# Dense blocks routed ahead of gathered blocks, and one-hot cells built inside the prompt loop

### Which function is being tuned?

```python
q = (hf @ w_q).reshape(T, PEER_HEADS, 2, PEER_DQ // 2)
s = jnp.einsum('thpd,hpkd->thpk', q, sub_keys)
v1, i1 = lax.top_k(s[:, :, 0], PEER_TOPK)
v2, i2 = lax.top_k(s[:, :, 1], PEER_TOPK)
cand = (v1[..., :, None] + v2[..., None, :])           # 16 x 16 pairs
cidx = (i1[..., :, None] * N_KEYS + i2[..., None, :])
top_s, pos = lax.top_k(cand, PEER_TOPK)
idx = jnp.take_along_axis(cidx, pos, axis=-1)          # 128 experts a token
gates = jax.nn.softmax(top_s, axis=-1)
# for each block of 128 tokens:
u = jnp.take(u_tab, ib, axis=0)
a = jax.nn.gelu(jnp.einsum('td,tkd->tk', xb, u))
ve = jnp.take(v_tab, ib, axis=0)
out = jnp.einsum('tk,tkd->td', gb * a, ve)
```

### What was edited?

- The prompt loop has 17 steps. The queries and scores of two head halves are computed in each of steps 0 to 7. Steps 2 to 9 route the dense blocks alone, in four slices of two heads and two blocks; steps 10 to 16 build the cells, 9 or 10 groups of 4 tokens in each.
- A group's one-hot rows are made by two VectorE operations on 128x512, one for each half of the key, where there were eight on 128x128. ScalarE multiplies the gate in, token by token.
- The stage of its own that built the cells is gone, and with it its 64 gathered rows. The first three dense pairs and pairs 4 to 18 route the gathered blocks (four slices of five pieces, whose scores wait in the area of `X`); pairs 4 to 18 take 3 row steps each, and pairs 19 to 63 take 5 or 6.
- `X` is written to HBM ahead of the prompt loop and read back at pair 32. The end of the prompt block moves to pairs 50 and 51.
- Tiles of the first pair are loaded during the last steps of the prompt loop.

The diff, cut to its core:

```diff
@@ -50,6 +50,10 @@
 NCHUNK = ND * P // TCHUNK
 NPAIR = NKEYS // 2
 GSPAN = 8
+STEPS = NKEYS // 8 + 1
+CELL_STEP = 10
+EXPERT_PAIR = (3, 9, 14, 19)
+PROMPT_PAIR = 50
...
-
-        T_PEER = T_LAT + len(lat_order)
+        T_PEER = T_LAT
+
+
+        def step_heads(s):
+
+            return range(2 * s, 2 * s + 2) if s < NQ // 2 else ()
+
+        def step_cells(s):
+
+            n = STEPS - CELL_STEP
+            i = s - CELL_STEP
+            return range(NPAIR * i // n, NPAIR * (i + 1) // n) if i >= 0 else ()
+
+        def step_slices(s):
+
+            j, half = (s - 2) // 2, s % 2
+            return [(j, k) for k in ((2, 3, 4) if half else (0, 1))] if 2 <= s < 10 else []
+
+        def pair_slices(p):
+
+            if p < 3:
+                return [(0, k) for k in ((0, 1), (2, 3), (4,))[p]]
+            j, k = (p + 1) // 5, (p + 1) % 5
+            return [(j, k)] if 1 <= j < 4 else []
...
 
-        BUILD_ROWS = [(g, g + 1) for g in range(NPAIR)]
-        left = ROWS + TOPK - NPAIR
-        DENSE_ROWS = [(NPAIR + left * p // NPAIR, NPAIR + left * (p + 1) // NPAIR) for p in range(NPAIR)]
+        def row_place(n):
+
+            c = n // TOPK
+            return c % 2, c // 2 * TOPK + n % TOPK
+
+        def row_share(p):
+
+            early = 3 * (min(p, 19) - 4)
+            if p <= 4:
+                return 0
+            return early + (ROWS + TOPK - 45) * max(p - 19, 0) // (NPAIR - 19)
+
+        DENSE_ROWS = [(row_share(p), row_share(p + 1)) for p in range(NPAIR)]
 
 
...
-            sp.wait_ge(s["pair_ready"], PH)
-            sp.wait_ge(s["pu_used"], P)
-            sp.wait_ge(s["pv_used"], P)
-            load_utile(2)
-            load_vtile(2)
             for c in range(NCHUNK):
                 sp.wait_ge(s["stage_filled"], (c + 1) * (TCHUNK // 4))
                 sp.dma_start(io["cells"][c], stage[c % 2].rearrange("p i t -> p (i t)")).then_inc(stage_stored[c % 2], 16)
+                if c == NCHUNK - 2:
+                    sp.wait_ge(s["pu_used"], P)
+                    load_utile(0)
+                    sp.wait_ge(s["pv_used"], P)
+                    load_vtile(0)
             sp.wait_ge(stage_stored[0], 16 * (NCHUNK // 2))
-            load_utile(0)
-            load_vtile(0)
-            sp.wait_ge(stage_stored[1], 16 * (NCHUNK // 2))
             load_utile(1)
             load_vtile(1)
+            sp.wait_ge(stage_stored[1], 16 * (NCHUNK // 2))
             load_gtile(0)
+            load_utile(2)
+            load_vtile(2)
             load_gtile(1)
             for p in range(NPAIR):
...
                     load_vtile(p + 3)
+                if p == NPAIR // 2:
+                    sp.wait_ge(s["gates_ready"], 5)
+                    sp.dma_start(XF, io["x1"]).then_inc(s["x_back"], 16)
+                    for c in range(2):
+                        sp.dma_start(gt2[c], io["mod_scratch"][c:c + 1, 5 * D:6 * D].to_broadcast([P, D])).then_inc(s["mod3_loaded"], 16)
...
 
+            for b in range(NB):
+                g.wait_ge(s["x1_ready"], b + 1)
+                g.dma_start(io["x1"][:, b * D:(b + 1) * D], X[:, b, :]).then_inc(s["x_spilled"], 16)
...
 
-            g.wait_ge(s["pair_ready"], PH)
-            g.wait_ge(s["pu_used"], P)
             for what, n in row_steps(0, ROWS + TOPK):
                 rows = urow if what == "dot" else vrow
+                if what == "dot" and n % (2 * TOPK * 2) == 0:
+                    g.wait_ge(s["topk_done"], 5 + n // (4 * TOPK))
                 if n >= RSLOTS:
                     g.wait_ge(s["urow_used"] if what == "dot" else s["vrow_used"], n - RSLOTS + 1)
-                at = IDX[:, n // P, n % P // TOPK, n % TOPK:n % TOPK + 1]
+                b, at = row_place(n)
                 g.indirect_dma_start(out=rows[n % RSLOTS], out_offset=None, in_=io["peer_u" if what == "dot" else "peer_v"],
...
+
+            def queries_out(i):
+                act.wait_ge(s["q_filled"], i + 1)
+                if i >= 2:
+                    act.wait_ge(s["s_filled"], i - 1)
+                A.copy(qTl[i % 2], bank[4 + i % 2][:, :]).then_inc(s["q_read"], 1)
+
+            def scores_out(i):
+                j, hh, half = i // 4, i // 2 % 2, i % 2
+                if i % 4 == 0 and j >= 2:
+                    act.wait_ge(s["topk_done"], j - 1)
+                act.wait_ge(s["s_filled"], i + 1)
+                ps = bank[6 + i % 2][:, :].rearrange("p (b n) -> p b n", b=NL)
+                A.copy(scg[:, j, :, hh, half, :], ps[:, 0:NG, :])
+                A.copy(sc[j % 2][:, :, hh, half, :], ps[:, NG:NL, :]).then_inc(s["s_read"], 1)
...
+            def hot_scaled(g):
+                act.wait_ge(s["match_ready"], g + 1)
+                for t in range(4 * g, 4 * g + 4):
+                    h = hot2[g % 2][:, t % 4, :]
+                    A.activation(h, h, ACT.Copy, scale=keyT[2][:, t:t + 1]).then_inc(s["hot_ready"], 1)
...
+                    if cells and k == PSTEP // 2:
+                        prompt_gelu(st)
+                    if st >= 1:
+                        n = (st - 1) * PSTEP + k
+                        if k == 0:
+                            act.wait_ge(s["pwgt_ready"], st)
+                        if n >= DSLOTS:
+                            act.wait_ge(s["pv_used"], n - DSLOTS + 1)
+                        A.activation(diag[n % DSLOTS], ident[:, :], ACT.Copy, scale=pwgt[:, n:n + 1]).then_inc(s["pdiag_ready"], 1)
+                    if heads and k % 4 == 1:
+                        scores_out(heads[k // 4])
+                    if heads and k % 4 == 3 and heads[k // 4] + 1 < NQ:
+                        queries_out(heads[k // 4] + 1)
+                    for g in cells[len(cells) * k // PSTEP:len(cells) * (k + 1) // PSTEP]:
+                        hot_scaled(g)
+                        if g:
+                            cells_out(g - 1)
+                if st == 2:
+                    prompt_exp(1)
+                if not cells:
+                    prompt_gelu(st)
+            cells_out(NPAIR - 1)
...
+            def dense_slice(j, k):
+
+                S = sc[j % 2].rearrange("p b h a n -> p (b h) a n")
+                cols = slice(32 * j, 32 * j + 32)
+                if k == 0:
+                    dve.wait_ge(s["s_read"], 4 * j + 4)
+                if k < 4:
+                    route(route_p, S, k, keyb[0][:, :, cols])
+                else:
+                    pick(route_p, 1, keyb[1][:, :, cols])
+                    dve.sem_inc(s["topk_done"], 1)
+                    shift_gates(route_p, GATED[:, :, cols].rearrange("p b (h k) -> p b h k", h=2), "pair_ready")
+                    dve.wait_ge(s["pair_ready"], j + 1)
+
+            def row_slice(j, k):
+
+                S = scg[:, j].rearrange("p b h a n -> p (b h) a n")
+                cols = slice(32 * j, 32 * j + 32)
+                sel = [x.rearrange("p (b n) -> p b n", b=NG) for x in route_g["sel"]]
+                if k < 4:
+                    route(route_g, S, k, sel[0])
+                else:
+                    experts(route_g, sel, IDX[:, :, cols], "topk_done")
+                    shift_gates(route_g, GATEG[:, :, cols].rearrange("p b (h k) -> p b h k", h=2), "pair_ready")
+                    dve.wait_ge(s["pair_ready"], 5 + j)
+
+            def hot_group(g):
+
+                if g >= 2:
+                    dve.wait_ge(s["cell_filled"], 4 * (g - 1))
+                keys = [k[:, 4 * g:4 * g + 4].unsqueeze(2).to_broadcast([P, 4, P]) for k in keyT[0:2]]
+                numbers = iota[:, :].unsqueeze(1).to_broadcast([P, 4, P])
+                V.tensor_tensor(hot1[g % 2], numbers, keys[0], ALU.is_equal)
+                V.tensor_tensor(hot2[g % 2], numbers, keys[1], ALU.is_equal).then_inc(s["match_ready"], 1)
...
+
+            for st in range(STEPS):
+                slices, cells = step_slices(st), list(step_cells(st))
+                if st == CELL_STEP:
+                    dve.wait_ge(s["exp_done"], 1)
+                    normalize(route_p, GATED.rearrange("p b (h k) -> p b h k", h=PH), 1)
+                if st < NQ:
+                    prompt_dots(st, range(0, 3))
+                if st >= 2:
+                    prompt_sum(st - 2)
+                if st == CELL_STEP:
+                    dve.wait_ge(s["key_ready"], 2)
+                if st == 0:
+                    best_eight(*pairs(route_p))
+                for j, k in slices[:1]:
+                    dense_slice(j, k)
+                for g in cells[:len(cells) // 2]:
+                    hot_group(g)
+                if st < NQ:
+                    prompt_dots(st, range(3, 6))
+                if st == 0:
+                    next_eight(*pairs(route_p))
+                    prompt_experts(1)
...
+                for g in cells[len(cells) // 2:]:
+                    hot_group(g)
+            prompt_sum(NQ - 1)
+            dve.wait_ge(s["psum_ready"], 2 * NQ)
 
...
-            dve.wait_ge(s["key_ready"], 2)
-            for g in range(NPAIR):
```

(223 more changed lines are left out.)

210 lines of the change are left out of this document (61 added, 149 removed).

### Where does the old version spend its time?

The page is one execution under the profiler, slowest core; times in us unless marked ns, Lnnn a source line. Parts: engine busy times, 40 slices in busy tenths (PEclk is TensorE's granted clock), DMA queues, the critical chain, the costliest instruction groups (busy, mean ns, idle before and its releaser), DMA issues.

```text
span 2368.6 us, 19625 instructions
## 1 busy us (share of the span) xinstructions
PE 2014.6 (85%) x6686; PEld 1194.8 (50%) x6686; DVE 1501.3 (63%) x3321; ACT 278.0 (12%) x604; POOL 941.6 (40%) x811
## 2 busy tenths in 40 slices
PE   4999898667887988989565558899999999999996
PEld 2445653223743434434354446566666666666663
DVE  1322523764258999999899994646655566655555
ACT  3101222101112211111121110000000000000000
POOL 1000000001003777777356664545555555555530
PEclk7999998888998999999755558999999999999998
DMA  8345111004515999999688889999999999999983
GB/s 307 111 142 206 65 36 36 0 0 146 194 45 188 361 344 378 331 340 326 226 306 324 309 302 366 408 382 408 408 408 408 409 394 408 408 409 408 402 318 131
DMA packets 192754, 657.25 MB, mean 277 GB/s; under 512 B 16143, under 2 KB 32730, under 8 KB 183120
## 3 DMA queue, kind: packets, MB, share of 16 engines
q0 software_dynamic: 114672, 418.94, 47.3%
q1 hardware_dynamic: 77984, 237.06, 26.3%
HBM read 635.97 MB, written 19.97 MB: 277 GB/s over the span
## 4 chain that ended last, share of the span: by engine, by line
PE 37%; DVE 28%; DMA 9%; issue 2%; ACT 1%; SPq 0%; DVEq 0%; ACTq 0%; PEldq 0%
PE bank L1915 16%; PE bank L1929 15%; DMA W<-in_peer_ut 8%; PE bank L1566 4%; DVE RA L1404 4%; DVE RA L1477 3%; DVE HA L1525 3%; DVE TA L1494 2%; DVE W L1404 2%; DVE HA L1524 2%; DVE TA L1311 1%; DVE TA L1322 1%; DVE DA L1314 1%; PE bank L1820 1%; DVE TA L1308 1%
## 5 line engine op out<-in xcount | busy, mean ns | idle before, releaser
L700 POOL DMA_INDIRECT RA<-in_peer_u,RA x256 | 380.0, 1484 | 431.0 <-DVE sml L1477 376.5
L1915 PE MATMUL bank<-RA,W 128*128 128x256 f32 x2048 | 462.3, 385 | 34.4 <-DMA W<-in_peer_ut 34.2
L1915 PEld LDWEIGHTS bank<-RA,W 128*128 128x128 f32 x2048 | 393.7, 193 | 121.3 <-DMA W<-in_peer_ut 34.5
L1929 PE MATMUL bank<-W,HA 128*128 128x512 f32 x1024 | 449.6, 592 | 0.0
L1494 DVE SCALAR_TENSOR_TENSOR TA<-RA,row_gates,TA 128x1024 f32<-128x1024 f32 x254 | 326.9, 1287 | 1.7
L1477 DVE CUSTOM_DVE_ANT_0 RA<-RA,HA 128x1024 f32<-128x1024 f32 x256 | 311.4, 1216 | 0.1
L1929 PEld LDWEIGHTS bank<-W,HA 128*128 128x128 f32 x1024 | 194.6, 190 | 218.5 <-issue 215.3
L700 POOL DMA_INDIRECT RA<-in_peer_v,RA x256 | 249.6, 975 | 118.9 <-issue 76.8
L1903 PE MATMUL bank<-HA 128*128 128x128 f32 x512 | 138.7, 452 | 116.3 <-DVE HA L1525 116.3
L1903 PEld LDWEIGHTS bank<-HA 128*128 128x128 f32 x512 | 119.8, 311 | 135.2 <-DVE HA L1525 126.9
L681 POOL DMA_INDIRECT RA<-in_peer_u,RA x86 | 106.6, 1239 | 202.8 <-DVE RA L1358 121.5
(11 more groups left out here) (295 smaller groups left out, 2225.7 us busy)
## 6 DMA issues: line engine op xcount, KB each, us to landing
W<-in_peer_ut SPq DMA_DIRECT2D x64, 1024.0 KB, 12.4
W<-in_peer_v SPq DMA_DIRECT2D x64, 1024.0 KB, 9.0
W<-in_w_ada SPq DMA_DIRECT2D x12, 2048.0 KB, 12.6
W<-in_peer_wq SPq DMA_DIRECT2D x8, 2048.0 KB, 10.9
cells<-W SPq DMA_DIRECT2D x8, 2048.0 KB, 9.4
W<-in_w_in SPq DMA_DIRECT2D x7, 2048.0 KB, 8.0
W<-in_w_out SPq DMA_DIRECT2D x4, 2048.0 KB, 8.5
DA<-cells SPq DMA_DIRECT2D x8, 1024.0 KB, 20.2
```

What stands on the lines that cost most here:

```text
L700: g.indirect_dma_start(out=rows[n % RSLOTS], out_offset=None, in_=io["peer_u" if what == "dot" else "peer_v"], in_offset=bass.IndirectOffs ...
L1915: ins = MM(ps[:, a * ND * P:(a + 1) * ND * P], utile[p % 3][:, a, k, :], h2T[:, k, 1 + NG:NB, :], start=(k == 0), stop=(k == KD - 1))
L1929: ins = MM(bank[2 * b + j][:, :], act_w[p % 2][:, a, b * P:(b + 1) * P], vtile[p % 3][:, a, j * 512:(j + 1) * 512], start=(p == 0 and a == ...
```

### How fast was the old version?

| what | value |
| --- | --- |
| time, median of 3 runs | 2369.53 us (2368.2 to 2371.32) |
| profiled execution: its time, its span | 2370.44 us, 2368.6 us |
| busy: PE, VectorE (DVE), GpSimd (POOL), ScalarE (ACT) | 85%, 63%, 40%, 12% |
| moved by DMA | 657.25 MB, mean 277 GB/s |
| of it gathers (software_dynamic queue, all copies of GpSimd) | 418.94 MB |
| of it tiles and weights (hardware_dynamic queue) | 237.06 MB |

### What was predicted before the run?

VectorE was taken to bound the prompt loop and cells, TensorE the first 19 pairs, DMA at 406 GB/s the others. 210 us saved before the pairs minus 173 returned gave 37 less: 2333 us, between 2300 and 2385.

### What happened to the run time?

Run time stayed within half a per cent, down by 0.17%.

The changed kernel takes 2366.2 us (median of 20 runs, 2363.95 to 2373.32). The kernel before took 2370.63 us beside it (20 runs). The ratio is 0.9983, interval 0.9976 to 0.999: faster by 4.4 us, or 0.17%, where 37 us, or 1.6%, were forecast. The profiled executions differ by 1 us (spans of 2368.6 and 2367.6 us); positions in time are read from the profiled execution of each kernel.

The account below looks back on a forecast made before the run.

Parts of the forecast that it names:

- The shape of the sum: Whole kernel: 210 us less before the pairs, 173 us back in the pairs and end, 37 us less in sum.
- Coming back: Pairs and end: 1110 us where the old kernel took 937, so 173 us of the saving return.
- The late pairs: The other 45 pairs, after the first 19: gathers, tiles and `X` make 328 MB, 808 us at 406 GB/s.
- The routing of the gathered blocks: Pairs 0 to 18: about 28 us a slice on VectorE, fitting because their rows leave it half idle.
- the pace of the loop's first steps: Prompt loop, VectorE setting the pace: 21 us for step 1 without routing, then eight steps of 26 us each.
- Step 1: Prompt loop, the step without routing: expected to take 21 us.
- the steps with half a slice of routing: Prompt loop, eight steps after the first one without routing: expected at 26 us each.
- 210 us won: From step 1 to the pairs' start: 455 us expected where the old order takes 665, 210 less.
- the cells with the change-over to the pairs: End of the prompt loop: seven steps with 9 groups at about 29.5 us each, then 20 us to change over.
- the forecast's 8 dots and 18 comparisons: Each loop step with 9 groups: dots near 1.2 us, comparisons near 0.65 us, beside 10.8 MB taking 26.5 us.
- The strongest way to the other side: Late pairs' TensorE clock falls towards 0.50, cell steps stretch to 35 us: end near 2390 us; slower given chance 0.18.

### Why was the prediction wrong in size?

What happened, in one line: the pairs start 181 us earlier and then last 180 us longer, because 64 rows of gathered picks (two copies of 0.52 MB each, 67 MB) moved from a stage where the DMA ran at 320 GB/s into pairs where it runs at 406 and has no more to give; 67 MB take 165 us at that rate. From the first pair to the end 355 MB moved before (937 us at 379 GB/s) and 423 MB now (269 us at 328, 810 at 406, 38 at 151).

- **The shape of the sum held.** It was forecast that the early part gets shorter and that most of it comes back in the pairs. Coming back was forecast as 173 us and measured as 180 (1117 us for pairs and end, before 937). The late pairs, forecast as 808 us from 328 MB at 406 GB/s, took 810 at 406 GB/s. With seven eighths of one tile left out of 44 pairs (40 MB) the kernel took 2274.47 us, 92 less; with half of a product left out of the same pairs, 2368.09 us, no change. So the bytes set those pairs; TensorE does not, and GpSimd, which issues the gathers, went from 338.52 to 400 us busy in 600 once the 40 MB were gone. The routing of the gathered blocks was said to fit beside pairs 0 to 18, and it did: up to 1520 us VectorE was busy 214.58 of 269 us, TensorE 259.73. The Trainium skill (DMA: Bandwidth & Descriptors, Where 436 GB/s comes from) puts the ceiling of the 16 SBUF AXI ports, through which the DMA engines move data, at 435 GB/s. Here no slice of 59 us goes over 411 and the long stretches stand at 406 to 408.
- **The step that failed: the pace of the loop's first steps.** Step 1 was put at 21 us and the steps with half a slice of routing at 26 us each, by VectorE's pace before; TensorE's share of a step was not added up at all. But the queries of two head halves (each of the 8 heads has two) now fall into each of these steps instead of one, and TensorE sets them. The chain of waits of the kernel after shows one head half in steady state, from score to score:

```profile
851.61 0.89 PE bank L1980 x8
852.50 0.86 PE bank L2020 x2
853.36 1.72 PE bank L1970 x4
855.08 1.72 PE bank L2020 x4
...
866.24 0.89 PE bank L1980 x8
```

  That is 866.24 - 851.61 = 14.63 us a head half and 29.3 us a step, with TensorE busy 174.92 of 177 us at full clock (granted 1.00, the level of 2.4 GHz). A step holds 16 products for the prompt's rows and 16 for queries; each 128x512 product stands in the profile as two instructions that follow each other by 0.43 us, so 32 of them make 27.5 us, and the scores 1.8. Steps 1 to 6 took 177 us where 21 + 5 x 26 = 151 were forecast: 26 us too long. With half of the query products left out of the loop the same six steps, from one GELU of ScalarE to another, took 148 us instead of 175, the pairs began 29 us earlier (2 of them won in step 0) and the kernel took 2338.77 us, 27 less. The trace of the kernel before already held the warning, in some ten steps of its loop:

```profile
860.00:1120.00 260.00, 231.58 (x574) 103.75 (x575) 250.79 (x753) 42.62 (x119) 188.66 (x165) 0.97 0.94 341
```

  TensorE (the first sum after the length) was busy for 231.58 of 260 us, 22.3 us of a step of 25.05, with the queries of one head half. Eight more products (6.9 us) and one more set of scores (0.9 us) make some 30 us, more than the 26 forecast. The Trainium skill (FP8 and Floating Point Precision, TensorE Precision Notes) says that true FP32 goes through the array in 4 passes; 4 times 512 columns at 2.4 GHz is an estimate of 0.85 us. The trace agrees with 0.86 us a product.
- **The rest of the difference.** Forecast: 210 us won, 173 given back. Measured: 181 and 180. Of what is missing ahead of the pairs, 26 us are these six steps; step 1 itself begins 4 us later (771 instead of 767), the next three steps took 80 us instead of 78, and the cells with the change-over to the pairs 211 + 12 = 223 us, where seven steps of 29.5 and 20 were forecast, 226.5. That the steps with cells came out so near is partly luck: the forecast's 8 dots and 18 comparisons make 21.3 us of VectorE and its bytes 26.5 us, and neither is 29.5. A step took 30.1 us, with VectorE busy for 148.28 of the 211 us and TensorE for 179.35, and half of the chain of waits there is TensorE's products. The 7 us in the pairs (1117 instead of 1110) were not traced to one cause; up to 1520 us TensorE twice stood idle, for 4.5 and 4.7 us, waiting for a tile that took 18 us to land.
- **The strongest way to the other side did not come.** It was that TensorE's clock falls towards 0.50 in the late pairs and that a step with cells takes 35 us. The granted clock was 0.91 there, between its two levels (1.00 is 2.4 GHz, 0.50 is 1.2), and no cost of it shows: with half a product less it was 0.83 and the time stood.
- **What was not separated in the forecast: the parts of the change.** The grouped one-hot rows with the gate on ScalarE, put alone into the kernel before, bring 2333.81 us, ratio 0.9837 (0.9819 to 0.9856). That is VectorE's 4.16 us for a group of four tokens and the gathered row behind it falling to 3.57, 64 times. Everything else in the change (routing the dense blocks first, cells inside the loop, the gathered rows all beside the pairs), added to that form, costs 32 us (2366.2 against 2333.81). From 743 us to the end both move nearly the same bytes: 578 MB with the grouped form alone (1587 us at 364 GB/s), 583 MB with the whole change (1625 us at 359), `X` read back among them. The new order moves 310 to 328 GB/s until 1520 us and then does not go over 406 to 408, while with the grouped form alone the cells' stage carries 64 rows at 376 GB/s, and beside the pairs' 390 GB/s TensorE still is 97% busy. That the 32 us come from this is read from the rates; which part of the new order costs them was not taken apart. Whether the order would win with its query products spread over more steps was not tried as a whole kernel; with half of them left out it still takes 2338.77 us, more than the form alone.

### What carries over to other kernels?

When DMA is near its limit in one stage, moving work there from another shifts time and does not remove it: add up the bytes of each stage and compare its rate with the highest that the trace shows, before counting what an emptied stage saves. When two units of work are packed into one step, add up every engine's share of the new step, not only that of the engine that set the old one: here TensorE was already busy for 22.3 of 25 us. And try the parts of a large change alone: here one part alone gains 37 us and the whole 4.

### What did the runs show that was not expected?

- TensorE's granted clock was lower where the engine waited more, and the time did not show it while the DMA was full. In 600 us of the late pairs (1600 to 2200) TensorE waited 91.5 us for the gated activations, at a granted clock of 0.91, and the record of a 128x512 product took 652 ns on average; with half of the other product left out it waited 184 us, at 0.82, and the record took 707 ns. In the pairs before it did not wait there, at 0.99, and the record took 592 ns. The cells' stage before, with TensorE busy for 105.79 of 200 us, stood at 0.50 (1.2 GHz).
- One VectorE comparison of 128x512 with both operands broadcast took 0.68 to 0.69 us, where the operations of 128x128 took 0.28 us (comparison) and 0.34 us (comparison and gate) on average; two of the first replace eight of the second, and the chain of waits falls by 0.59 us a group.
